# Hybrid decoder layer, first pass of FFN 1: sums of squares, order of gate and up, identity matmuls, and who adds what

**Trace summary.** The page is one execution under the profiler, slowest core; times in us unless marked ns, Lnnn a source line. Parts: engine busy times, 40 slices in busy tenths (PEclk is TensorE's granted clock), DMA queues, the critical chain, the costliest instruction groups (busy, mean ns, idle before and its releaser), DMA issues. The chain is left out here.

```text
span 1112.1 us, 12751 instructions; the slowest of 8 cores (1102.5 to 1112.1 us)
## 1 busy us (share of the span) xinstructions
PE 1064.5 (96%) x4972; PEld 873.7 (79%) x4972; DVE 667.5 (60%) x823; ACT 428.0 (38%) x608; POOL 202.7 (18%) x137
## 2 busy tenths in 40 slices
PE   7879999999999999999999999799999999989986
PEld 7668888888888888888888888678888776867865
DVE  1767656556565655655555655878423534689885
ACT  3544141414232232414131413542222444578775
POOL 0562211222222222221112001654000000000000
PEclk6889999999999999999999999899999899999998
DMA  7101021111212121111121504012363122599991
GB/s 229 47 30 57 23 73 38 57 57 55 59 39 76 38 76 37 60 38 58 38 76 38 185 5 133 0 58 68 108 190 95 57 71 73 195 295 327 327 341 62
DMA packets 32972, 108.12 MB, mean 97 GB/s; under 512 B 3704, under 2 KB 3984, under 8 KB 32656
## 3 DMA queue, kind: packets, MB, share of 16 engines
q1 hardware_dynamic: 32768, 107.25, 30.5%
q10 hardware_dynamic: 144, 0.05, 0.0%
HBM read 106.76 MB, written 0.52 MB: 96 GB/s over the span
## 5 line engine op out<-in xcount | busy, mean ns | idle before, releaser
L1028 DVE TENSOR_TENSOR fT<-fT,PS 128x512 f32<-128x512 f32 x160 | 108.7, 685 | 87.2 <-PE PS L853 87.1
L524 DVE TENSOR_TENSOR w_lo<-w_raw,w_hi 128x1024 fp32r<-128x1024 f32 (+1 forms) x73 | 95.1, 1305 | 73.4 <-ACT w_hi L519 73.4
L853 PE MATMUL PS<-h_hi,w_hi 128*128 128x512 f32 x320 | 125.6, 393 | 6.0 <-DVE h_lo L891 6.0
L853 PE MATMUL PS<-h_lo,w_hi 128*128 128x512 f32 x320 | 125.4, 392 | 0.0
L853 PE MATMUL PS<-h_hi,w_lo 128*128 128x512 f32 x320 | 125.2, 391 | 0.0
L829 PE MATMUL PS<-u_hi,w_hi 128*128 128x512 f32 x288 | 112.0, 389 | 0.0
L829 PE MATMUL PS<-u_lo,w_hi 128*128 128x512 f32 x288 | 112.0, 389 | 0.0
L829 PE MATMUL PS<-u_hi,w_lo 128*128 128x512 f32 x288 | 112.0, 389 | 0.0
L534 POOL TENSOR_TENSOR s_a<-w_raw 128x512 f32<-128x512 f32 x18 | 29.9, 1660 | 395.8 <-DMA w_raw<-in_weights 217.8
L519 ACT ACTIVATE w_hi<-s_a 128x1024 fp32r<-128x1024 f32 x18 | 19.1, 1060 | 203.8 <-PE PS L853 186.3
L829 PE MATMUL PS<-c,w_hi 128*128 128x512 f32 x288 | 88.6, 389 | 0.0
(11 more groups left out here) (318 smaller groups left out, 2279.8 us busy)
## 6 DMA issues: line engine op xcount, KB each, us to landing
w_raw<-in_weights SPq DMA_DIRECT2D x118, 512.0 KB, 3.8
w_more<-in_weights SPq DMA_DIRECT2D x56, 512.0 KB, 11.5
fT<-in_xt SPq DMA_DIRECT2D x8, 512.0 KB, 12.4
xT<-in_xt SPq DMA_DIRECT2D x8, 512.0 KB, 6.1
w<-in_cmp_w SPq DMA_DIRECT2D x16, 256.0 KB, 3.1
early_gains<-in_early_gains SPq DMA_DIRECT2D x1, 1536.0 KB, 8.8
late_gains<-in_late_gains SPq DMA_DIRECT2D x1, 1024.0 KB, 11.3
out<-h_tok SPq DMA_DIRECT2D x2, 256.0 KB, 2.2
```

What stands on the lines that cost most here:

```text
L524: dve.tensor_tensor(lo, src, hi.bitcast(F32), ALU.subtract).then_inc(lo_ready, 1)
L853: mm = pe_.matmul(PS[:, bank, :], a, b, start=(c == 0 and s == 0), stop=(c == 1 and s == 2))
L1028: dve.tensor_tensor(half(fT, m, h), half(fT, m, h), src, ALU.add).then_inc(f_kept, 1)
```

**Old kernel.**

| what | us |
|---|---|
| identity matmuls, 22 records for 11 matmuls | 2.49 to 7.47 |
| matmuls that sum the squares of half 0, 64 records | 9.36 to 22.0 |
| table load of ScalarE before the first square root | 15.23, 1.28 long |
| first FFN matmul | 27.03 |
| second pass begins (VectorE multiplies gate by up of the first) | about 47.4 |
| waits of TensorE for u_lo, 7 of them, up to 100 us | 12.2 in all, longest 5.8 |
| granted clock 12 to 30 us, 37 to 40 us, 71 to 76 us | 0.50, 0.50, 0.55 |
| granted clock 42 to 66 us, 76 to 100 us | 1.00 |
| last input sum of GpSimd ends | 84.8 |
| TensorE busy over the whole span | 1064.5 (96%) |

**Task.**

```python
def _rmsnorm(x, g):
    x32 = x.astype(jnp.float32)
    y = x32 * lax.rsqrt(jnp.mean(x32 * x32, axis=-1, keepdims=True) + EPS)
    return (y * g.astype(jnp.float32)).astype(x.dtype)

def _swiglu(u, wg, wu, wd):
    return (jax.nn.silu(u @ wg) * (u @ wu)) @ wd

# in the layer, x (1, 1024, 1024), D_FF = 2816
f = _swiglu(_rmsnorm(h, ffn1_pre_g[i]), ffn1_w_gate[i], ffn1_w_up[i], ffn1_w_down[i])
h = h + 0.5 * _rmsnorm(f, ffn1_post_g[i])
```

**Change tried.** Squares of both halves are added on VectorE into chunk 0, and one set of four matmuls with ones takes the sum over partitions; before, TensorE summed all chunks of half 0 and GpSimd added those of half 1. ScalarE makes a square root of a constant first thing. The warming identity matmuls go from 11 to 38, and 3 and 8 more stand before and after the first row. In the passes with c = 0 gate and up alternate by chunk. VectorE scales one chunk ahead, and makes the first four of the eight sums of inputs; GpSimd makes the other four, now ahead of its first sums of weights. Splits of weights and the silus move within the orders of ScalarE and VectorE.

```diff
--- before.py
+++ after.py
@@ -91,7 +91,7 @@
     FFN2_AT[_step] = U_FFN2 + sum(4 if s[0] == "gu" else 2 for s in FFN2_STEPS[:FFN2_STEPS.index(_step)])
 
 R_OUT = 16 * ITERS
-WARM_UP = 11
+WARM_UP, WARM_SUMS, WARM_ROW = 38, 3, 8
 
 
 
@@ -372,6 +372,7 @@
     sq_ready, rms_ready, rstd_ready = sem("sq_ready"), sem("rms_ready"), sem("rstd_ready")
     sq_pooled, sq_summed, sums_ready = sem("sq_pooled"), sem("sq_summed"), sem("sums_ready")
     rb_ready, rb_kept = sem("rb_ready"), sem("rb_kept")
+    x_squared, inputs_pooled = sem("x_squared"), sem("inputs_pooled")
     x_normed, inputs_summed, sum_hi, sum_lo = sem("x_normed"), sem("inputs_summed"), sem("sum_hi"), sem("sum_lo")
     b2_made, b2_hi, b2_lo = sem("b2_made"), sem("b2_hi"), sem("b2_lo")
     weights_summed, product_done, chain_kept, chain_added = (
@@ -551,7 +552,7 @@
 
     def adds(k):
 
-        return sum(KC // 2 - 1 if x in SHARED else KC - 1 for x in NORM_ORDER[1:NTH[k]])
+        return sum(KC // 2 - 1 if x in SHARED else KC - 1 for x in NORM_ORDER[2:NTH[k]])
 
     def squares(k, c):
         return half(xT if k < 2 else sq_buf if k < 4 else fT, c, k % 2)
@@ -589,25 +590,23 @@
         dve.wait_ge(sq_pooled, adds(k) + KC // 2 - 1)
         dve.tensor_tensor(squares(k, 1), squares(k, 1), squares(k, 0), ALU.add).then_inc(sq_summed, 1)
 
+    def dve_add_square(dve, k, c):
+
+        dve.wait_ge(sq_ready, KC * k + c + 1)
+        if k + c > 1:
+            dve.wait_ge(x_squared, (KC - 1) * k + c - 1)
+        dve.tensor_tensor(squares(k, 0), squares(k, 0), squares(k, c), ALU.add).then_inc(x_squared, 1)
+
     def pe_sum_up(pe_, k):
 
         if k in SHARED:
             pe_.wait_ge(sq_summed, KC // 2 * (SHARED.index(k) + 1))
         else:
-            pe_.wait_ge(sq_pooled, adds(k) + KC - 1)
+            pe_.wait_ge(*((x_squared, (KC - 1) * (k + 1)) if k < 2 else (sq_pooled, adds(k) + KC - 1)))
         total = squares(k, 1 if k in SHARED else 0)
         for t in range(4):
             mm = pe_.matmul(PS[:, norm_bank(k), t:t + 1], total[:, t * P:(t + 1) * P], ones[:, 0:1],
                             start=(t == 0), stop=True, skip_group_check=True)
-        mm.then_inc(sums_ready, 1)
-
-    def pe_sum_chunks(pe_):
-
-        for c in range(KC):
-            pe_.wait_ge(sq_ready, c + 1)
-            for t in range(4):
-                mm = pe_.matmul(PS[:, norm_bank(0), t:t + 1], squares(0, c)[:, t * P:(t + 1) * P], ones[:, 0:1],
-                                start=(c == 0 and t == 0), stop=(c == KC - 1), skip_group_check=True)
         mm.then_inc(sums_ready, 1)
 
     def pe_row(pe_, k):
@@ -659,20 +658,28 @@
         dve.wait_ge(uhi_ready, 8 * h + c + 1)
         dve.tensor_tensor(half(u_lo, c, h), half(fT, c, h), half(u_hi, c, h).bitcast(F32), ALU.subtract).then_inc(ulo_ready, 1)
 
+    def input_pairs():
+
+        return [[fT[:, 4 * i + 2 * j:4 * i + 2 * j + 2, h * HALF:(h + 1) * HALF] for j in range(2)] for h in range(2) for i in range(2)]
+
+    def dve_inputs(dve):
+
+        b0, _, b2, b3 = input_pairs()
+        for j in range(2):
+            dve.wait_ge(ulo_ready, 8 + 2 * j + 2)
+            dve.tensor_tensor(b2[j], b2[j], b0[j], ALU.subtract).then_inc(inputs_summed, 1)
+            dve.wait_ge(ulo_ready, 8 + 4 + 2 * j + 2)
+            dve.wait_ge(inputs_summed, 2 * j + 1)
+            dve.tensor_tensor(b3[j], b3[j], b2[j], ALU.subtract).then_inc(inputs_summed, 1)
+
     def pool_inputs(pool):
 
-        b0, b1, b2, b3 = [[fT[:, 4 * i + 2 * j:4 * i + 2 * j + 2, h * HALF:(h + 1) * HALF] for j in range(2)] for h in range(2) for i in range(2)]
-        for j in range(2):
-            pool.wait_ge(ulo_ready, 8 + 2 * j + 2)
-            pool.tensor_tensor(b2[j], b2[j], b0[j], ALU.subtract).then_inc(inputs_summed, 1)
-            pool.wait_ge(ulo_ready, 8 + 4 + 2 * j + 2)
-            pool.wait_ge(inputs_summed, 2 * j + 1)
-            pool.tensor_tensor(b3[j], b3[j], b2[j], ALU.subtract).then_inc(inputs_summed, 1)
+        b0, b1, _, b3 = input_pairs()
         for j in range(2):
             pool.wait_ge(inputs_summed, 2 * j + 2)
-            pool.tensor_tensor(b0[j], b3[j], b0[j], ALU.subtract).then_inc(inputs_summed, 1)
+            pool.tensor_tensor(b0[j], b3[j], b0[j], ALU.subtract).then_inc(inputs_pooled, 1)
         for j in range(2):
-            pool.tensor_tensor(b1[j], b1[j], b3[j], ALU.subtract).then_inc(inputs_summed, 1)
+            pool.tensor_tensor(b1[j], b1[j], b3[j], ALU.subtract).then_inc(inputs_pooled, 1)
 
 
     SUM_ORDER = {"c2": 0, "c3": 1, "c1": 2, "c4": 3}
@@ -690,11 +697,11 @@
             act.wait_ge(sums_ready, 2)
             act.wait_ge(inputs_summed, 4)
         elif name == "c3":
-            act.wait_ge(inputs_summed, 6)
+            act.wait_ge(inputs_pooled, 2)
         else:
 
             act.wait_ge(gu_ready, 8)
-            act.wait_ge(inputs_summed, 8)
+            act.wait_ge(inputs_pooled, 4)
         for j in range(2):
             src, (hi, _) = sum_piece(name, j)
             act.activation(hi, src, ACT.Copy).then_inc(sum_hi, 1)
@@ -747,6 +754,7 @@
 
     def gu_count(t, q, i):
 
+
         return (8 if t else 0) + 2 * q + i + 1
 
     def pe_gate_up(pe_, t, h, c, after_step=None):
@@ -760,7 +768,9 @@
                 pe_.wait_ge(h_done, 4 * LAST)
         elif q >= 2:
             pe_.wait_ge(h_done, 4 * t + q - 1)
-        for i, k in [(i, k) for i in range(2) for k in range(KC)]:
+
+        order = [(i, k) for k in range(KC) for i in range(2)] if t == 0 and c == 0 else [(i, k) for i in range(2) for k in range(KC)]
+        for n, (i, k) in enumerate(order):
             if h == 0 and k == 0:
                 pe_.wait_ge(lo_ready, SPLIT_AT["unit", u + i, 0])
             if t == 0 and c == 0 and i == 0:
@@ -773,7 +783,7 @@
             if k == KC - 1:
                 mm.then_inc(gu_ready, 1)
             if after_step is not None:
-                after_step(KC * i + k)
+                after_step(n)
 
     def input_block(name, k):
         if name[0] == "b":
@@ -1214,9 +1224,8 @@
                                pattern=[[1, P]], channel_multiplier=-1).then_inc(masks_made, 1)
             pool.wait_ge(masks_made, 12)
             pool.memset(gla_causal[0:CHUNK, CHUNK:P], 0.0).then_inc(masks_made, 1)
-            pool_norm(pool, 1)
+            pool_inputs(pool)
             pool_sums(pool, 0)
-            pool_inputs(pool)
             for m in range(1, MATRICES):
                 pool_sums(pool, m)
             for k in NORM_ORDER[2:]:
@@ -1228,6 +1237,7 @@
         def _(act):
             act.dma_start(vec[:, :], A["vec"]).then_inc(vec_loaded, 16)
             act.wait_ge(const_ready, 2)
+            act.activation(rms[:, 0, 8:9], eps[:, :], ACT.Sqrt)
             act.activation(eps4[:, :], eps[:, :], ACT.Copy, scale=4.0)
 
             for c in range(KC):
@@ -1236,18 +1246,18 @@
             act_sqrt(act, 0)
             for c in range(KC):
                 act_high(act, 0, c)
+                if c == 0:
+                    act_split(act, "unit", 1)
                 act_square(act, 1, c, fT, x_in)
-                if c == 2:
-                    act_split(act, "unit", 1)
             act_split(act, "unit", 2)
+            act_split(act, "unit", 3)
             act_silu(act, 0, 0)
             act_sqrt(act, 1)
-            act_split(act, "unit", 3)
-            act_split(act, "matrix", 0, 0)
             for c in range(KC):
                 act_high(act, 1, c)
-                if c == 5:
+                if c == 4:
                     act_silu(act, 0, 1)
+            act_split(act, "matrix", 0, 0)
             act.wait_ge(x_normed, 2 * KC)
             act_keep_row(act, 1)
             act_silu(act, 0, 2)
@@ -1334,26 +1344,32 @@
             dve.wait_ge(vec_loaded, 16)
             g = vec[:, VEC_AT["ffn1_post_g"]:VEC_AT["ffn1_post_g"] + KC]
             dve.tensor_scalar(g, g, 0.5, None, ALU.mult).then_inc(vec_kept, 1)
+            for c in range(1, KC):
+                dve_add_square(dve, 0, c)
             dve_split(dve, "unit", 0)
             dve_norm(dve, 0)
+            dve_unit(dve, 0, 0)
             for c in range(KC):
-                dve_unit(dve, 0, c)
-                if c > 0:
-                    dve_low(dve, 0, c - 1)
-                if c == 4:
+                if c + 1 < KC:
+                    dve_unit(dve, 0, c + 1)
+                dve_low(dve, 0, c)
+                if c == 0:
                     dve_split(dve, "unit", 1)
-            dve_low(dve, 0, KC - 1)
+                if c >= 2:
+                    dve_add_square(dve, 1, c - 1)
             dve_split(dve, "unit", 2)
+            dve_add_square(dve, 1, KC - 1)
+            dve_split(dve, "unit", 3)
             dve_h(dve, 0, 0)
             dve_norm(dve, 1)
-            dve_split(dve, "unit", 3)
+            dve_unit(dve, 1, 0)
             for c in range(KC):
-                dve_unit(dve, 1, c)
-                if c > 0:
-                    dve_low(dve, 1, c - 1)
-                if c == 6:
```

(21 more changed lines are left out.)

**Estimate beforehand.** The time was taken to hang on when TensorE finishes the first FFN tile. That tile ending 21 us earlier, less some 3 us given back, made 1122.5 - 18 = 1104.5 us, range 1098 to 1114.

**After the run.** The edit saved 0.97% of the run time.

The changed kernel takes 1108.64 us (median, 1103.03 to 1131.4) against 1120.15 us of the kernel before, measured beside it. The ratio is 0.9903, with a 95% interval of 0.9877 to 0.9929: about 11 us less. The spans of the profiled execution run from 1092.5 to 1102.4 us over the cores (before: 1102.5 to 1112.1).

What follows compares the result with a forecast made beforehand.

Steps and rivals of the forecast that it cites:

- everything hangs on when the passes are over and what follows at full pace: TensorE runs almost without a gap after 91 us; time hangs on ending the first FFN tile, at 90.94 us before.
- the front: Before the first FFN matmul: squares added on VectorE let it start near 20.3 us, 6.5 us gained.
- the passes: First FFN tile: first pass ends near 35 us, second near 47, tile near 70, 21 us earlier.
- what is given back: After the passes: GpSimd adds weights after its inputs, ScalarE's last silu waits behind them, some 3 us.
- a gain for the third pass: Third pass of the first tile: VectorE no longer shares its port with GpSimd, so the 5.8 us wait goes.
- The rival: Warming matmuls at half rate until 19.7 us, products stall over 20 us behind late weight sums: 1128 us; slower 0.03.

**Why the prediction was right in direction and range, and one term of its sum was not.**

**The outcome.** The kernel became about 11 us faster (ratio 0.9903, 0.9877 to 0.9929), where 18 were forecast. The main cause is that the first FFN tile's four passes on TensorE end 21.6 us earlier (median of the cores, 91.4 to 69.8 us), and that the seven products of summed inputs and summed weights behind them take 10.4 us longer (19.0 to 29.4 us), because their inputs are late: GpSimd makes its sums of weights behind its sums of inputs, and those additions stretch VectorE's own work. With the weight sums made first the products took 25.5 us; with GpSimd's input sums cut to almost nothing besides, they took 19.04 us, without a gap, and the kernel's ratio fell to 0.9808. The two together are the whole of the 10.4 us. How they would share it if the input sums were cut first was not measured.

**How close it was.** The measured 1108.64 us lie 4.1 us above the forecast of 1104.5 us, inside its range of 1098 to 1114. That is closer than the gain, 11 for 18, because the kernel before came out at 1120.15 us and not at the 1122.5 us from which the forecast subtracted. This part is luck.

**Right: everything hangs on when the passes are over and what follows at full pace.** The first down matmul, behind the products, comes 11.2 us earlier, the spans are 10.6 us shorter at the median. Later stretches add or take less than 1 us.

**Right, nearly: the front.** It was said that adding the squares on VectorE instead of by matmuls with ones lets the first FFN matmul start 6.5 us earlier. It starts 6.1 us earlier at the median. The matmuls with ones went from 12.64 to 1.05 us. Two small parts missed in ways that the forecast did not see: the last add ended at 15.77, not 14.6 us, and the row of the norm was made at half pace (1.92 us for what takes 1.05 later in the same kernel), after TensorE had stood idle for 2.4 us ahead of the sums.

**Right: the passes.** A tile end near 70 us and 21 us of gain were forecast, and 70.93 us on the slowest core and 21.6 us at the median were measured. On that core the first pass took 14.3 us (21.96 to 36.26), where 14.7 had been forecast. The third took 10.9 us on it where it had taken 20.1, the wait of 5.8 us being gone. All four take 48.95 us, where 192 matmuls need 43.6 at full pace and the kernel before took 64.6. With gate and up in the old order they took 57.5 us, so the alternation by chunk is worth 8.5 us within them (5.3 us up to the first down matmul, as the products then wait less). Of the other 7.2 us, 3.5 come from VectorE being free of GpSimd: with all eight sums of inputs back on GpSimd, the passes took 52.45 us. The remaining 3.7 us were not taken apart. The longer warming was no part of it: with eleven identity matmuls the passes took the same 48.95 us, though the granted clock was 0.50 until 23 us on the core read. In the changed kernel the fourth to seventh of the first pass's eight chunks start 1.86 us apart, the pace of VectorE's three operations for one (1.87 us), and not that of six matmuls (1.4 us).

**The term that was mis-sized: what is given back.** The forecast named the right mechanism (weight sums behind the input sums on GpSimd, the last silu behind them on ScalarE) and gave it 3 us; it cost 10.4. On TensorE of the slowest core they are a wait of 6.3 us, twelve matmuls at half pace right behind it (0.43 instead of 0.23 us each, 2.5 us), and a further wait of 1.0 us before the fifth product, with small gaps beside. Behind them stand two things that the forecast does not name for this stretch.

First, GpSimd is slower beside VectorE than alone. Alone, in the kernel before, a sum of inputs took 2.38 us and a sum of weights 1.29 (GpSimd's timeline, with VectorE idle beside both rows):

```profile
46.02 1.29 POOL L534 TENSOR_TENSOR s_a<-w_raw 128x512 f32<-128x512 f32 x1 [5.08 <-DMA w_raw<-in_weights]
...
75.10 4.75 POOL L673 TENSOR_TENSOR fT<-fT 128x1024 f32<-128x1024 f32 x2
```

In the changed kernel its four sums of inputs took 3.31, 3.33 and twice 2.7 us, with a wait of 1.16 between, and the first two weight sums 2.26 and 2.12, so that the first summed weights were ready at 76.5 us. At the lengths alone that would have been near 71.2 us (an estimate: 58.95 + 4 x 2.4 + 2 x 1.3), the silu, 3.4 us behind them on ScalarE as measured, would have ended near 74.6, and TensorE, done with the first product near 73.6, would have waited some 1 us and not 6.3.

Second, it works both ways: VectorE is slower beside GpSimd. With the weight sums made first the wait for the silu was gone, and TensorE waited 3.9 us for remainders of the summed inputs from VectorE, with matmuls at half pace behind that wait too, so the products were still 6.5 us longer than without a gap. On VectorE single operations beside GpSimd's additions took 3.23, 1.92 and 2.78 us where they take 1.23, 0.43 and 0.69 alone, and a pair that takes 2.35 took 4.55: 7.8 us of stretch. With GpSimd's input sums cut short these operations had their short lengths again and the 6.5 us were gone. The forecast had used just this stretch as a gain for the third pass, with a row of 2.46 us for a 0.68 us operation, and did not ask where GpSimd's work went instead. It went from the third pass into the stretch before the products.

**Which operations are stretched.** Those with both inputs in the SBUF (the remainders, the sums) and the cast of h are; the multiplication of the silu by up, with one input in PSUM, took 0.67 us in the midst of them, and the scaling with a PSUM input 0.74. This is as the Trainium skill has it, on the page "SBUF — State Buffer", section "Who interferes with whom": a VectorE instruction with two SBUF inputs contends with a GpSimd instruction that reads SBUF. The trace agrees for subtractions of two SBUF inputs (0.69 to 2.77 us). The cast of h, with one SBUF input, was stretched as well, from 0.43 to 1.92 us.

**The wait that is named is not always the one that counts.** The list of waits put TensorE's 6.3 us down to the fourth silu of the tile. With that silu moved ahead of what held it, TensorE waited 7.0 us one product later, and the products took 29.5 us. The last thing that the third product needed was ScalarE's copy of the first product's result, at 82.31 us; the remainders of the summed weights had been ready at 77.71. Silu and copy were in one queue on ScalarE behind GpSimd's additions, which ScalarE's own wait shows: in the changed kernel 11.10 us of idle time until the first summed weights (s_a) were there.

**The rival.** The strongest case for a slower kernel had been that the warming matmuls stay at half pace until 19.7 us and that the products stall by over 20 us behind late weight sums. The first half did not come about: the 76 records of identity matmuls took 10.92 us, from 0.22 us each in the first 2 us to 0.10 us each from 7.4 us on. The second half did, at half its size: the weight sums were late, for 10.4 us.

**What to carry to other kernels.**

Moving element-wise work between VectorE and GpSimd moves the contention as well: price an operation with two SBUF inputs at the row where both engines work, on both sides, and ask what critical stretch the additions now fall beside. When a stage is made to end earlier by 20 us, list what the next stage needs and when each engine delivers it, in the order of each engine's program; here the gain was cut by what stood late in one queue, and not by the one step that the wait was named for. An order in which two outputs advance together by input chunk pays where the inputs come slower than the matmuls, since it leaves one chunk's work behind the last input instead of a whole output's.

**What the runs showed of the hardware that was not expected.**

The granted clock read 1.00 from the start of the changed kernel, but the first identity matmuls ran at half of their later pace: 9 records started in the 2 us from 2.4 us, 20 in the 2 us from 8.4 us (windows of the identity matmuls: stretch, busy time and count of PE and of PEld, granted clock, DMA). The column does not show the slow pace at which a kernel starts, the durations do. The Trainium skill, page "TensorE: Matmul & The Clock Gate", section "Part 1: The HAM clock gate", has TensorE start at 1.2 GHz and rise to 2.4 GHz with activity; the pace of the rows agrees with that and their clock column does not.

```profile
2.40:4.40 2.00, 1.92 (x9) 1.93 (x10) 1.00 0.83 159
...
8.40:10.40 2.00, 2.00 (x20) 2.00 (x20) 1.00 1.02 299
```

A pause of 2.4 us (13.40 to 15.82 us) behind 10.9 us of these matmuls was followed by a granted clock of 0.50 between 17.8 and 19.6 us, while the row's matmuls ran.
